# The shared expert's down products behind the expert loop, and one tile of gathered rows turned in other PSUM banks

**Profile.** The page is one execution under the profiler, slowest core; times in us unless marked ns, Lnnn a source line. Parts: engine busy times, 40 slices in busy tenths (PEclk is TensorE's granted clock), DMA queues, the critical chain, the costliest instruction groups (busy, mean ns, idle before and its releaser), DMA issues.

```text
span 1212.0 us, 16581 instructions
## 1 busy us (share of the span) xinstructions
PE 1079.4 (89%) x5866; PEld 533.9 (44%) x5866; DVE 435.6 (36%) x985; ACT 211.1 (17%) x455; POOL 257.6 (21%) x278
## 2 busy tenths in 40 slices
PE   6999899999999969999999989988999899899970
PEld 3455445557776566443333333333343334333430
DVE  1446865315643375223213221322123122212225
ACT  4311110003331041021101110111011111111110
POOL 1021222002204000113133222221323132223220
PEclk9999999998999979999999999999999999999995
DMA  9888899756636931959999999999999999999937
GB/s 320 318 304 311 259 352 262 216 189 233 191 125 240 360 120 49 384 190 363 369 387 387 387 371 374 391 388 361 373 373 382 365 375 375 380 344 390 365 75 238
DMA packets 80902, 370.73 MB, mean 306 GB/s; under 512 B 12914, under 2 KB 27295, under 8 KB 52664
## 3 DMA queue, kind: packets, MB, share of 16 engines
q1 hardware_dynamic: 47088, 258.50, 53.7%
q0 software_dynamic: 26240, 79.72, 24.4%
q10 hardware_dynamic: 7540, 32.07, 7.4%
HBM read 342.62 MB, written 66.02 MB: 337 GB/s over the span
## 4 chain that ended last, share of the span: by engine, by line
PE 55%; DMA 33%; DVE 7%; issue 2%; ACT 1%; SPq 1%; POOL 0%; DVEq 0%; POOLq 0%; ACTq 0%
DMA mem<-in_w_up_e 31%; PE pb L1517 15%; PE pb L1208 10%; PE pb L1363 4%; PE pb L1212 3%; PE pb L1537 3%; PE pb L1096 2%; PE pb L1123 2%; PE pb L1341 2%; PE pb L1434 2%; PE pb L1491 2%; PE pb L1282 2%; PE pb L1295 1%; SPq L609 1%; DVE mem L1807 1%
## 5 line engine op out<-in xcount | busy, mean ns | idle before, releaser
L1517 PE MATMUL pb<-mem 128*32 128x512 f32 (+2 forms) x1792 | 349.7, 604 | 27.3 <-DMA mem<-in_w_up_e 26.9
L1517 PEld LDWEIGHTS pb<-mem 128*32 128x32 f32 (+2 forms) x1792 | 119.9, 130 | 243.2 <-issue 242.7
L1537 PE MATMUL pb<-mem 128*32 128x512 f32 (+2 forms) x896 | 177.4, 597 | 2.6 <-issue 2.6
L2010 DVE SCALAR_TENSOR_TENSOR mem<-pb,mem 128x256 f32<-128x256 f32 x48 | 32.4, 675 | 319.6 <-ACT mem L1066 245.6
L1096 PE MATMUL pb<-mem 128*128 128x128 f32 (+2 forms) x649 | 95.4, 284 | 57.6 <-ACT mem L1053 28.2
L781 POOL DMA_INDIRECT y_d<-mem x48 | 69.8, 1453 | 299.8 <-DVE mem L2016 186.1
L1208 PE MATMUL pb<-mem 128*128 128x384 f32 x384 | 128.9, 490 | 0.0
L1096 PEld LDWEIGHTS pb<-mem 128*128 128x128 f32 (+2 forms) x649 | 73.0, 146 | 114.8 <-issue 48.9
L1537 PEld LDWEIGHTS pb<-mem 128*32 128x32 f32 (+2 forms) x896 | 56.9, 129 | 97.8 <-issue 97.8
L776 POOL DMA_INDIRECT mem<-h_d,mem x54 | 60.2, 1116 | 185.1 <-issue 139.1
L1208 PEld LDWEIGHTS pb<-mem 128*128 128x128 f32 x384 | 71.2, 190 | 56.4 <-issue 7.3
(11 more groups left out here) (262 smaller groups left out, 957.9 us busy)
## 6 DMA issues: line engine op xcount, KB each, us to landing
mem<-in_w_gate_e SPq DMA_DIRECT2D x64, 1024.0 KB, 16.4
mem<-in_w_up_e SPq DMA_DIRECT2D x64, 1024.0 KB, 24.4
mem<-in_w_down_e SPq DMA_DIRECT2D x64, 1024.0 KB, 23.0
mem<-in_w_ada SPq DMA_DIRECT2D x24, 1024.0 KB, 10.7
mem<-in_w_in SPq DMA_DIRECT2D x8, 1536.0 KB, 13.5
mem<-new_d POOLq DMA_DIRECT2D x16, 512.0 KB, 7.8
out<-in_cache_k_w ACTq DMA_DIRECT2D x8, 1020.0 KB, 7.4
out<-in_cache_v_w ACTq DMA_DIRECT2D x8, 1020.0 KB, 20.8
```

Of the source, the lines that this page charges most:

```text
L1517: mm = eng.matmul(pb[t % 2][lo:hi, :].rearrange("p (q f) -> p q f", q=2), lhsT=xT[t][:, k, lo:hi], rhs=wgu[c][:, :, k, :], start=(k == 0), ...
L1537: mm = eng.matmul(pb[2 + half][lo:hi, :], lhsT=he[t][:, f, lo:hi], rhs=wdn[c][:, f, 512 * half:512 * half + 512], start=(f == 0), stop=(f ...
L2010: eng.scalar_tensor_tensor(out=hh[t].rearrange("p (k f) -> p f k", k=2), in0=pairs(pb[t % 2][:, FE:2 * FE]), scalar=gcol[t], in1=pairs(sge ...
```

**Timings so far.**

| what | value |
|---|---|
| time, median of 3 runs | 1217.28 us (1215.32 to 1218.15) |
| the profiled execution: time, span | 1213.8 us, 1212.0 us |
| PE busy over the span | 1079.4 us, 89% |
| DVE busy, ACT busy, POOL busy | 435.6 us, 211.1 us, 257.6 us |
| from 480 to 532 us, around the start of the loop | 15.58 MB moved, mean 300 GB/s; the DMA view has slices of 1.3 us with a share of 0.0 to 0.3 between the prefetched weights |
| from 740 to 900 us, in the loop | PE busy 140.92 us of 160; DMA share 1.02, 378 GB/s; granted clock 0.99 |
| from 1140 to 1160 us, near the end of the loop | PE busy 20.00 us of 20; DMA share 0.69, 254 GB/s |
| from 1180 to 1190 us, behind the loop | PE busy 0; DMA share 0.54, 85 GB/s |
| shared down products, PE | 506.2 to 525.3 us |

**Reference program.**

```python
h2 = _rmsnorm(x, norm2_g) * (1 + sc2) + sh2
# _moe, on the rows xt of h2:
a = jnp.einsum('nd,edf->nef', xc, w_gate_e)
b = jnp.einsum('nd,edf->nef', xc, w_up_e)
hc = jax.nn.silu(a) * b * gc[..., None]
routed = jnp.einsum('nef,efd->nd', hc, w_down_e)
shared = (jax.nn.silu(xt @ w_gate_s) * (xt @ w_up_s)) @ w_down_s
# and then
x = x + g2 * (routed + shared)
```

**Modification.** The down products of the shared expert move behind the loop. Their weights are loaded once the last pass has done its gate and up products, into the first expert's buffer; DVE multiplies each product by `g2` and adds it to `x_t`. `y_d` is now filled with zeros in all its rows, as `z_d` was. Apart from that, the middle of the three gathered tiles is turned in banks 2 and 3, so it no longer waits for the copies of the first tile; the third waits for those of the first.

```diff
+XB = (4, 2, 4)
-YB = (0, 1, 2, 3)
-YROWS = (2, 2, 1)
...
-    items += [("wo", 0), ("wo", 1), ("wo", 2), ("sgate", 0), ("sup", 0), ("sdown", 0)]
-    slots += [0, 1, 2, 0, 1, 2]
+    items += [("wo", 0), ("wo", 1), ("wo", 2), ("sgate", 0), ("sup", 0)]
+    slots += [0, 1, 2, 0, 1]
...
-        y_row = [at(m_cv + 2 * NTOK + D * i, D) for i in range(2)] + [at(m_vr, D)]
+        wd = at(m_hT, 2, D)
+        shared_t = [at(m_vr + 512 * i, 512) for i in range(2)]
...
-            eng.wait_ge(s_sca, 32)
+            eng.wait_ge(s_sca, 16 * ZW)
...
             load_dn(3, first[3])
-            eng.wait_ge(s_sd_, 2 * TILES)
             load_gu(3, first[3])
...
+            eng.wait_ge(s_gu, 3 * groups)
+            eng.dma_start(wd, a["w_down_s"].rearrange("z (k p) n -> p (z k) n", p=P)).then_inc(s_cst, 16)
             eng.wait_ge(s_all, 1)
...
-            for half in range(2):
-                eng.dma_start(y_d[NTOK:TR, 512 * half:512 * half + 512], zero[:, 0:512]).then_inc(s_sca, 16)
-            for r0 in range(0, TR, P):
-                n = min(P, TR - r0)
-                eng.dma_start(z_d[r0:r0 + n, :], zero[0:n, 0:D]).then_inc(s_scb, 16)
+            for to, done in ((y_d, s_sca), (z_d, s_scb)):
+                for r0 in range(0, TR, P):
+                    n = min(P, TR - r0)
+                    eng.dma_start(to[r0:r0 + n, :], zero[0:n, 0:D]).then_inc(done, 16)
...
-            for j, tt in enumerate(ORDER):
-                if j >= 3:
-                    eng.wait_ge(s_yw[j % 3], 16)
-                for half in range(2):
-                    u = 2 * j + half
-                    eng.wait_ge(s_sd_, u + 1)
-                    eng.activation(y_row[j % 3][0:nt(tt), 512 * half:512 * half + 512], pb[YB[u % 4]][0:nt(tt), :],
-                                   ACT.Copy).then_inc(s_ysh, 1)
-                eng.wait_ge(s_ysh, 2 * j + 2)
-                eng.dma_start(y_d[tok(tt), :], y_row[j % 3][0:nt(tt), :]).then_inc(s_yw[j % 3], 16)
-
             def x_evac(t, i):
                 eng.wait_ge(s_tp, 6 * i + 2 * t + 1)
-                eng.activation(xT[t][:, 0:4, :], pb[4][:, :].rearrange("p (k n) -> p k n", k=4), ACT.Copy
+                eng.activation(xT[t][:, 0:4, :], pb[XB[t]][:, :].rearrange("p (k n) -> p k n", k=4), ACT.Copy
                                ).then_inc(s_xa, 1)
             for t in range(ET):
                 x_evac(t, 0)
...
-            ring_in(n_d)
-            wd = ring[slots_of[n_d]][:, 0:2 * D].rearrange("p (k n) -> p k n", k=2)
             eng.wait_ge(s_hs, 2)
-
-            def shared_down(u):
-                tt, half = ORDER[u // 2], u % 2
-                if u >= 4:
-                    eng.wait_ge(s_ysh, u - 3)
-                for f in range(2):
-                    mm = eng.matmul(pb[YB[u % 4]][0:nt(tt), :], lhsT=hs[:, f, tok(tt)], rhs=wd[:, f, 512 * half:512 * half + 512],
-                                    start=(f == 0), stop=(f == 1))
-                mm.then_inc(s_sd_, 1)
-
-            for u in range(10):
-                shared_down(u)
 
             def x_turn(t, i):
                 eng.wait_ge(s_ga[t], 16 * i + 16)
                 for k in range(KD):
-                    mm = turn(pb[4 + k // 4][:, P * (k % 4):P * (k % 4 + 1)], xg[t][:, P * k:P * (k + 1)], P)
+                    mm = turn(pb[XB[t] + k // 4][:, P * (k % 4):P * (k % 4 + 1)], xg[t][:, P * k:P * (k + 1)], P)
                     if k % 4 == 3:
                         mm.then_inc(s_tp, 1)
             for t in range(ET):
-                if t:
-                    eng.wait_ge(s_xa, t)
-                    eng.wait_ge(s_xd, t)
+                if t == 2:
+                    eng.wait_ge(s_xa, 1)
+                    eng.wait_ge(s_xd, 1)
                 x_turn(t, 0)
-            eng.wait_ge(s_ysh, 10)
             eng.wait_ge(s_meta, 2)
             groups = eng.value_load(meta[0:1, P:P + 1], min_val=QUART, max_val=ITERS - 2)
             with eng.Fori(0, groups) as i:
...
                 eng.wait_ge(s_w23, 64 * i + 64)
                 x_ready(2)
                 gate_up(2, range(KD))
-                for t in range(ET):
-                    if t:
-                        eng.wait_ge(s_xa, 3 * i + t + 3)
-                        eng.wait_ge(s_xd, 3 * i + t + 3)
-                    x_turn(t, i + 1)
+                x_turn(0, i + 1)
+                eng.wait_ge(s_ya, 3 * i + 3)
+                eng.wait_ge(s_yd, 3 * i + 3)
+                x_turn(1, i + 1)
+                eng.wait_ge(s_xa, 3 * i + 4)
+                eng.wait_ge(s_xd, 3 * i + 4)
+                x_turn(2, i + 1)
                 h_turn(2)
                 slots(i + 2)
                 eng.wait_ge(s_wdn[1], 32 * i + 32)
                 eng.wait_ge(s_ht, 3 * i + 3)
+                eng.wait_ge(s_xa, 3 * i + 5)
+                eng.wait_ge(s_xd, 3 * i + 5)
                 down(2, 0)
                 down(2, 1)
+
+            def shared_down(u):
+                tt, half = ORDER[u // 2], u % 2
+                if u >= 8:
+                    eng.wait_ge(s_ysh, u - 7)
+                for f in range(2):
+                    mm = eng.matmul(pb[u % 8][0:nt(tt), :], lhsT=hs[:, f, tok(tt)], rhs=wd[:, f, 512 * half:512 * half + 512],
+                                    start=(f == 0), stop=(f == 1))
+                mm.then_inc(s_sd_, 1)
+            eng.wait_ge(s_ya, 3 * groups + 1)
+            eng.wait_ge(s_yd, 3 * groups + 1)
+            eng.wait_ge(s_cst, 32)
+            for u in range(2 * TILES):
+                shared_down(u)
...
-                eng.tensor_copy(xT[t][:, 4:8, :], pb[5][:, :].rearrange("p (k n) -> p k n", k=4)).then_inc(s_xd, 1)
+                eng.tensor_copy(xT[t][:, 4:8, :], pb[XB[t] + 1][:, :].rearrange("p (k n) -> p k n", k=4)).then_inc(s_xd, 1)
...
+            for u in range(2 * TILES):
+                tt, cols = ORDER[u // 2], slice(512 * (u % 2), 512 * (u % 2) + 512)
+                n, s = nt(tt), int(tt == SAMPLE)
+                eng.wait_ge(s_sd_, u + 1)
+                eng.tensor_tensor(shared_t[u % 2][0:n, :], pb[u % 8][0:n, :], g2[s][0:n, cols], ALU.mult).then_inc(s_ysh, 1)
+                eng.wait_ge(s_ysh, u + 1)
+                link(eng.tensor_tensor(x_t[0:n, tt, cols], x_t[0:n, tt, cols], shared_t[u % 2][0:n, :], ALU.add))
             for j, tt in enumerate(ORDER):
...
```

More of the change, by code:

```diff
@@ L475, in build @@
         s_h2w = [sem(f"s_h2w{i}") for i in range(2)]
-        s_yw = [sem(f"s_yw{i}") for i in range(len(YROWS))]
         s_lg, s_rz, s_sc, s_su, s_sg, s_hs, s_sd_, s_ysh, s_M, s_G, s_gw, s_rT, s_meta = (
@@ L587, in _ @@
                     src = w_o[:, :, sum(WO_W[:i]):sum(WO_W[:i + 1])]
-                elif kind == "sdown":
-                    dst = slot[:, 0:2 * D].rearrange("p (k n) -> p k n", k=2)
-                    src = a["w_down_s"].rearrange("z (k p) n -> p (z k) n", p=P)
                 else:
@@ L793, in _ @@
                 eng.dma_start(dst, src).then_inc(s_g2, 16)
-            for i, tiles in enumerate(YROWS):
-                eng.wait_ge(s_yw[i], 16 * tiles)
             eng.wait_ge(s_meta, 2)
@@ L798, in _ @@
             added, also, copied = (eng.alloc_register(n) for n in ("added", "also", "copied"))
-            eng.reg_mov(added, 32)
+            eng.reg_mov(added, 16 * ZW)
             eng.reg_mov(also, 16 * ZW)
@@ L833, in _ @@
                 scatter(z_d, s_scb, 2, *fifth[1:])
-            eng.wait_ge(s_sca, 48 * groups + 32)
+            eng.wait_ge(s_sca, 48 * groups + 16 * ZW)
             eng.wait_ge(s_scb, 32 * groups + 16 * ZW)
@@ L1389, in _ @@
             router(TILES - 1)
-            n_g, n_u, n_d = (ring_uses(k, 0) for k in ("sgate", "sup", "sdown"))
+            n_g, n_u = (ring_uses(k, 0) for k in ("sgate", "sup"))
             eng.wait_ge(s_wg, 15)
@@ L2025, in _ @@
                 eng.wait_ge(s_ixm, i + 1)
-                eng.wait_ge(s_sca, 48 * i + 16)
+                eng.wait_ge(s_sca, 48 * i + 16 * ZW - 16)
                 eng.wait_ge(s_scb, 32 * i + 16 * ZW - 16)
@@ L2034, in _ @@
                     x_evac(t, i + 1)
-                eng.wait_ge(s_sca, 48 * i + 32)
+                eng.wait_ge(s_sca, 48 * i + 16 * ZW)
                 eng.wait_ge(s_scb, 32 * i + 16 * ZW)
```

**Predicted.** It took TensorE to bound the kernel ahead of the loop and the weight stream inside it from the fourth pass. Terms: 20.7 + 3.3 - 6 = 18 us less, 1199 us, range 1192 to 1207.

**Outcome.** New time over old: 0.9869, so faster.

| | before | after |
|---|---|---|
| time, median of 4 runs | 1217.47 us (1215.32 to 1218.15) | 1202.81 us (1197.49 to 1204.44) |
| ratio, 95% interval | | 0.9869 [0.9846, 0.9891] |
| profiled execution: span | 1212.0 us | 1201.6 us |
| PE busy, DVE busy | 1079.4 us, 435.6 us | 1090.0 us, 448.8 us |
| granted clock, mean | 0.968 | 0.957 |

What follows compares the result with a forecast made beforehand.

Steps and rivals of the forecast that it cites:

- The start of the loop moves the stream: Ahead of the loop: without down units and two waits the loop starts near 509.6, 20.7 us earlier, and the refill too.
- The DMA engines were idle ahead of the first refill: Between the first weights and the end of gate_up(1) the DMA engines were idle, so the refill moves forward by 20.7 us.
- its way to end slower: VectorE over 3 us a unit, DMA-limited stream ends no earlier: tail costs 18 against 3.3, 1232 us; slower over 0.2%: 0.03.
- The stream itself keeps its length: In the loop: the full weight stream moves forward by the same 20.7 us as the refill of the weights.
- Inside the loop the removed waits are no gain: In passes that the weights bound, removing two evacuation waits a pass, 28.2 us in all, gains nothing.
- What the waits turn into: In the loop: the wait for up weights grows from 26.9 us by as much as the removed waits.
- Behind the last weights: Passes behind the last wait for up weights keep the gain: two waits in each of two passes, 3.3 us.
- The tail: Behind the loop: final sums start about 19.4 us after the last evacuation of routed rows, before 13.4; 6 us lost.

**Why the prediction was right, and where its terms were off.**

The prediction said 18 us less, 1199 us, in a range from 1192 to 1207 us. Measured were 14.7 us less, 1202.81 us: inside the range, in the direction that was forecast.

The main cause of the gain is TensorE's time ahead of the expert loop. The shared down products held it for 19.07 us there, and in that time no buffer could come free for the next weights. Without them, and without two of the waits between the turns, the loop's first weight load was issued 20.0 us sooner, counted from the last work that both kernels share. That TensorE's time does it, and not the copies or the row writes, was shown by putting 20 unread products back in the old place, with no copies and no row writes: the first weight load came 18.0 us later again, and the kernel took 1218.55 us, as before the change (ratio 1.0007). And that the weight stream passes such a shift on was seen in six traces: from the first refill to the last wait for weights it took 575.0 to 577.1 us, whether TensorE was faster or slower within the loop.

- **The start of the loop moves the stream: predicted 20.7 us, measured 20.0 us.** Right in mechanism. The size was a little off because the prediction took the turns at the clock of before. The clock fell to 0.50 at this place in both kernels. In the kernel before the shared products met it; once they were gone the turns did, and took 4.42 us where the same 24 turns behind the long products took 2.93 us.
- **The DMA engines were idle ahead of the first refill: only just.** The prediction took them as idle between the first weights and the release, and its way to end slower rested on their being the limit instead. In the kernel before they moved nothing from 542.0 to about 546 us, but were mostly busy from 526 to 541 us with the fourth expert's weights and with row transfers. In the changed kernel only some 2 us without a transfer were left (528.7 to 530.6 us). So the slower outcome did not happen, but by an estimate from this gap, with the same transfers ahead of it, the stream could have started only some 2 us sooner still.
- **The stream itself keeps its length.** The prediction moved its end by as much as its start. In the profiled execution of the changed kernel it took 577.1 us instead of 575.0, so 2.1 us of the gain were missing. In a kernel with the same loop, but nothing of the shared step behind it, it took 575.3 us, though the low clock cost it as much (its gate and up products were busy 361.4 us, in the changed kernel 360.2 us). So this is more likely the scatter of single executions than the change, but it wasn't settled; it is the largest part of the 3 us by which the sum was off.
- **Inside the loop the removed waits are no gain.** Right: a pass held up by weights takes 41.2 to 41.3 us in the mean in every kernel, while the first passes, which TensorE sets, fell from 38.22 to 36.57 us. With the middle tile turned in the other banks, and the shared down products left ahead of the loop, the kernel took 1216.07 us against 1218.21 us, ratio 0.9988 with an interval that holds 1.
- **What the waits turn into.** Here a step of the prediction failed: it said that the wait for up weights would grow by as much as the removed 28.2 us. It grew by 14.7 us, from 26.9 to 41.6 us. Another 10.5 us went into gate and up products, busy 360.2 us instead of 349.7, since TensorE resumed at a granted clock of 0.50 behind many of the waits (9.96 us for products that take 7.10 at the full clock); 4.0 us went into a longer wait for ScalarE's copy ahead of the third tile's down products. Nearly all of it lies within the 41.2 us of a pass and changed no time.
- **Behind the last weights: predicted 3.3 us, measured 2.8 us.** The removed waits gave the 3.3 us. But the third tile's products behind the last wait for weights ran longer at the low clock, 9.30 us instead of 8.78, and 0.5 us went there. With the middle tile in the other banks alone these products took 8.78 us, as before the change, and the stretch was 3.2 us shorter.
- **The tail: predicted to give back 6 us, measured 5.8 us.** The final sums began 19.88 us after the last copy of routed rows instead of 14.12. With the shared down products left out behind the loop it was 14.94 us and the kernel took 1195.73 us. TensorE sets the pace of the tail, with 1.72 us for a unit (half a row tile) that costs DVE 1.4 us.

In sum 20.0 - 2.1 + 2.8 - 5.8 = 14.9 us, against 14.7 us between the medians. That these agree so closely is partly luck, as the sum comes from one execution of each kernel and the 2.1 us may be scatter.

**What to carry to other kernels.**

Where a stream of loads is full from the first freed buffer on, the time of a loop is set by when that first buffer comes free. Work that holds the engine which frees it costs nearly its whole length there (18.0 us for 19.14 us of products here), and is cheaper at the end, where it overlaps with the last stores and loads (4.9 to 5.8 us for 17.52 us). Look also at how much idle time the loads ahead leave: here 4 us shrank to some 2 us. Waits removed inside such a loop buy only what lies outside the stream's reach, and should be priced by counting the passes behind the last wait for weights. To compare two traces, cut both spans at the same events: here the profiled spans differed by 10.4 us and the medians by 14.7, because the part ahead of the change varied by 5 us from one execution to the next.

**What the runs showed of the hardware.**

The time from the start of the program to the end of the shared gate and up products varied from 505.9 to 511.0 us over six profiled executions. The two kernels with the front part of before had 505.9 and 511.0 us, the four with that of after 507.3 to 510.7 us. Between before and after part of the difference was the granted clock in the attention part: two products of 64 rows by 512 columns took 2.07 us in after at 286.60 us, where the clock was 0.50 from 284 to 292 us, and 1.12 us in before at 284.40 us, where it was 0.99 or more.

Around the start of the loop, the DMA view of after (505 to 570 us, slices of 1.6 us) reached 429 to 438 GB/s in its highest slices:

```profile
GB/s 438 392 240 74 358 408 429 429 429 434 418 407 402 318 97 76 232 429 429 429 418 313 300 297 335 305 315 418 345 411 424 423 419 426 433 415 418 405 391 323
```

In the loop, with gathers and additions among them, 368 to 379 GB/s were the mean at a DMA share of 1.00 or more. The Trainium skill, page "DMA: Bandwidth & Descriptors", section "Where 436 GB/s comes from", gives 435 GB/s as the ceiling of the ports, and the highest slice, 438, lies within 1% of it; the same section lets a limit of about 358 GB/s of the memory bind for loads from HBM, which these slices of a core working alone exceed, so the measurement decides.

TensorE's lower clock came behind small products and an idle time as short as the 0.88 us ahead of the first turns (0.50 from 511 to 513 us), and alike ahead of the wide shared products in before, behind 0.97 us (mean clock 0.65 from 505 to 508 us and 0.78 from 508 to 511 us). Behind those wide products the turns ran at 1.00, in spite of two idle times of 0.83 us between them (527 to 531 us).
